# Twelve weight blocks of the second layer's modulation map, taken from TensorE to ScalarE and GpSimd

### What is the reference?

```python
def modulation(cvec, w_mod, b_mod):
    m = (jax.nn.silu(cvec) @ w_mod + b_mod)[..., None, :]
    return jnp.split(m, MOD_CHUNKS, axis=-1)          # w_mod: 1024 x 6144 for each layer, two vectors (c_ctx, c)

def layer(x, cvec, p, ctx):
    sh1, sc1, g1, sh2, sc2, g2 = modulation(cvec, p['w_mod'], p['b_mod'])
    h = rmsnorm(x, p['norm1_g']) * (1.0 + sc1) + sh1
    mix, ctx_tensors = token_mixers(h, p, ctx)
    x = x + g1 * mix
    h = rmsnorm(x, p['norm2_g']) * (1.0 + sc2) + sh2
    x = x + g2 * (jnp.square(jax.nn.relu(h @ p['w_mlp1'])) @ p['w_mlp2'])
    return x, ctx_tensors
```

### What does the change do?

Twelve `mod1` blocks (4 to 15) leave the unit order; of the four rounds woven into the MLP only one stays, behind unit 23 (the round ahead of unit 0 stays too). Their weights are loaded into the three places of `xbuf` (`factor_loaded`). For each block ScalarE multiplies the weights by the conditioning value of their row, for both vectors (`part_rows`), GpSimd adds four such blocks up and then folds the halves (`part_sum`), and TensorE takes the column sum (`part_products`) behind units 19, 35 and 51. The first of these loads stands behind MLP unit 1's, after the first `sum_w` load, and SyncE waits there for `x_wo` (the end of the first layer's attention residual), as `xbuf` must be free. `mod_columns`, `mod_rows` and `modulation` of the first third move from the second quarter to the fourth, and seven of the twelve `late_w` loads to units 56 to 63.

```diff
-LATE_AFTER = {6 + 4 * e: e for e in range(LATE)}
+LATE_AT = [6 + 4 * e for e in range(5)] + [56, 57, 58, 60, 61, 62, 63]
+LATE_AFTER = {j: e for e, j in enumerate(LATE_AT)}
...
-NEXT_MOD = {6 * n + 5: range(MOD_GAP + 4 * n, MOD_GAP + 4 * n + 4) for n in range(4)}
+NEXT_MOD = {23: range(MOD_GAP, MOD_GAP + 4)}
+PRODUCT_SUMS = {16 * n + 19: n for n in range(3)}
...
-        mods = run(l + 1, "mod1", 16) + run(l + 1, "mod2", 4, SUM_BLOCKS) if l + 1 < DEPTH else []
+        mods = run(l + 1, "mod1", 4) + run(l + 1, "mod2", 4, SUM_BLOCKS) if l + 1 < DEPTH else []
...
+        part_sum, part_new = arena_s[:, 512:2560], arena_s[:, 2560:4608]
...
                             .then_inc(sum_loaded[p % SUM_PLACES], 16)
+                        if p == 0:
+                            sp.wait_ge(x_wo, KT)
+                        if p >= TT:
+                            sp.wait_ge(parts_ready, p - TT + 1)
+                        c0 = (p // 4 + 1) * 512
+                        sp.dma_start(xbuf[:, p % TT, :].rearrange("p (k n) -> p k n", k=2),
+                                     w_mod_r[k0:k0 + 256, c0:c0 + 512].rearrange("(k p) n -> p k n", p=P))\
+                            .then_inc(factor_loaded[p % TT], 16)
...
+                def part_products(n):
+
+                    pe.wait_ge(parts_added, 4 * (n + 1))
+                    for q in range(4):
+                        v, a = q % 2, 256 * (q // 2)
+                        ins = nc.tensor.matmul(seg_ps[32 * q:32 * q + 32, 0, a:a + 256], hot[:, 27 - 4 * n - v:59 - 4 * n - v],
+                                               part_sum[:, 512 * v + a:512 * v + a + 256], start=False, stop=n == 2,
+                                               skip_group_check=True)
+                    ins.then_inc(parts_read, 1)
...
-                        if l + 1 < DEPTH and (q, j) == (1, 9):
+                        if l + 1 < DEPTH and 16 * q + j in PRODUCT_SUMS:
+                            part_products(PRODUCT_SUMS[16 * q + j])
+                        if l + 1 < DEPTH and (q, j) == (3, 7):
                             mod_columns(l + 1, 0)
...
+                def part_rows(q, b):
+
+                    p = 4 * q + b
+                    act.wait_ge(factor_loaded[p % TT], 16 * (p // TT + 1))
+                    if b and 4 * q + b > 1:
+                        act.wait_ge(parts_added, 4 * q + b - 1)
+                    elif q:
+                        act.wait_ge(parts_read, q)
+                    for k in range(2):
+                        for v in range(2):
+                            a = 1024 * k + 512 * v
+                            ins = nc.scalar.activation((part_new if b else part_sum)[:, a:a + 512],
+                                                       xbuf[:, p % TT, 512 * k:512 * k + 512], ACT.Copy,
+                                                       scale=csil[:, v, 2 * b + k:2 * b + k + 1])
+                    ins.then_inc(parts_ready, 1)
...
                         ahead("mlp", 16 * q + 8 + 2 * b + 1)
+                        if l + 1 < DEPTH and q < 3:
+                            part_rows(q, b)
...
                 if l + 1 < DEPTH:
+                    for q in range(3):
+                        for b in range(1, 4):
+                            pool.wait_ge(parts_ready, 4 * q + b + 1)
+                            if 4 * q + b > 1:
+                                pool.wait_ge(parts_added, 4 * q + b - 1)
+                            nc.gpsimd.tensor_tensor(part_sum, part_sum, part_new, ALU.add).then_inc(parts_added, 1)
+                        pool.wait_ge(parts_added, 4 * q + 3)
+                        nc.gpsimd.tensor_tensor(part_sum[:, 0:1024], part_sum[:, 0:1024], part_sum[:, 1024:2048], ALU.add)\
+                            .then_inc(parts_added, 1)
                     square_sum(l + 1, 0)
```

More of the change, by code:

```diff
@@ L341, in backbone_step @@
             modrows[at] = arena_s[:, 4096 + 4 * PPW:4096 + 4 * PPW + 512]
-        late_w = [arena_s[:, a:a + 1024] for a in (512, 1536, 2560, 3584, 4608, 6240)] + [xbuf[:, t, :] for t in range(TT)]
-        early_w = late_w[0:6] + [bc_cm[:].rearrange("p j t -> p (j t)")[:, 0:1024],
+        spare_w = [arena_s[:, a:a + 1024] for a in (512, 1536, 2560, 3584, 4608, 6240)]
+        early_w = spare_w + [bc_cm[:].rearrange("p j t -> p (j t)")[:, 0:1024],
                                  dts[:].rearrange("p i n -> p (i n)")[:, 0:1024]]
-        late_w += [arena_g[:, T:T + 1024], bc_cm[:].rearrange("p j t -> p (j t)")[:, 0:1024],
-                   dts[:].rearrange("p i n -> p (i n)")[:, 0:1024]]
+        late_w = spare_w[4:6] + [arena_g[:, T:T + 1024], bc_cm[:].rearrange("p j t -> p (j t)")[:, 0:1024],
+                                 dts[:].rearrange("p i n -> p (i n)")[:, 0:1024]]
+        late_w += [xbuf[:, t, :] for t in range(TT)] + spare_w[0:4]
+        part_sum, part_new = arena_s[:, 512:2560], arena_s[:, 2560:4608]
         sum_w = [arena_g[:, 4 * T + 1024 * s:4 * T + 1024 * s + 1024] for s in range(SUM_PLACES)]
@@ L442, in backbone_step @@
                           sem("ysq_ready"), sem("yn_ready"), sem("ytrans"), sem("ssd_hi"), sem("ssd_ready"))
-        gate_ready, gated_ready, merged_step, merged_full, m_hi, m_ready = (sem("gate_ready"), sem("gated_ready"),
-                          sem("merged_step"), sem("merged_full"), sem("m_hi"), sem("m_ready"))
+        gate_ready, gated_ready, merged_full, m_hi, m_ready = (sem("gate_ready"), sem("gated_ready"),
+                          sem("merged_full"), sem("m_hi"), sem("m_ready"))
         scaled_ready, relu_ready, hid_hi, hid_ready = sem("scaled_ready"), sem("relu_ready"), sem("hid_hi"), sem("hid_ready")
         ysum_ready = sem("ysum_ready")
-        shift_hi, first_row = sem("shift_hi"), sem("first_row")
+        shift_hi = sem("shift_hi")
         late_loaded, pre_ready = sem("late_loaded"), sem("pre_ready")
@@ L450, in backbone_step @@
         sum_loaded = [sem(f"sum_loaded{s}") for s in range(SUM_PLACES)]
+        factor_loaded = [sem(f"factor_loaded{t}") for t in range(TT)]
+        parts_ready, parts_added, parts_read = sem("parts_ready"), sem("parts_added"), sem("parts_read")
         block_summed, sum_read = sem("block_summed"), sem("sum_read")
@@ L458, in backbone_step @@
         kv_out, out_staged, out_stored, ytm_done = sem("kv_out"), sem("out_staged"), sem("out_stored"), sem("ytm_done")
-        dve_link, pool_link, kvd_ready, act_free = sem("dve_link"), sem("pool_link"), sem("kvd_ready"), sem("act_free")
+        dve_link, pool_link, kvd_ready = sem("dve_link"), sem("pool_link"), sem("kvd_ready")
         block = ctx.enter_context(nc.Block())
@@ L719, in _ @@
                     params_in(l + 1)
-                    later = [("mod1", i) for i in range(16)] + [("mod2", i) for i in range(SUM_BLOCKS, 32 - MOD_START - LATE)]
+                    later = [("mod1", i) for i in range(4)] + [("mod2", i) for i in range(SUM_BLOCKS, 32 - MOD_START - LATE)]
                     for name, i in later[0:MOD_GAP]:
@@ L745, in _ @@
                             sp.wait_ge(state_out, 64)
+                        if e == 5:
+                            sp.wait_ge(parts_ready, 12)
+                        if e == 8:
+                            sp.wait_ge(parts_read, 3)
                         k0, c0 = (l + 1) * D + (i % 4) * 256, (i // 4 + 4) * 512
@@ L844, in mod_products @@
                         ins = nc.tensor.matmul(dst[at:at + 32, :], c4[:, a:a + 32], w[:, k, :], start=i < 2,
-                                               stop=i >= (14 if name == "mod1" else 30), skip_group_check=True)
+                                               stop=i >= ((2 if of else 14) if name == "mod1" else 30), skip_group_check=True)
                     return ins
@@ L1306, in mod_rows @@
                     name = ("mod1", "mod2")[part]
-                    if of * 2 + part:
+                    if of * 2 + part == 2:
+                        act.wait_ge(parts_read, 3)
+                    elif of * 2 + part:
                         done(name, (15, 31)[part], of=of)
@@ L1641, in _ @@
                     for b in range(4):
-                        if l + 1 < DEPTH and (q, b) == (1, 3):
+                        if l + 1 < DEPTH and (q, b) == (3, 3):
                             mod_rows(l + 1, 0)
@@ L2245, in _ @@
                     for b in range(4):
-                        if l + 1 < DEPTH and (q, b) == (1, 2):
+                        if l + 1 < DEPTH and (q, b) == (3, 0):
                             modulation(l + 1, 0)
```

### What did one profiled run look like?

The page is one execution under the profiler, slowest core; times in us unless marked ns, Lnnn a source line. Parts: engine busy times, 40 slices in busy tenths (PEclk is TensorE's granted clock), DMA queues, the critical chain, the costliest instruction groups (busy, mean ns, idle before and its releaser), DMA issues.

```text
span 1409.6 us, 21236 instructions
## 1 busy us (share of the span) xinstructions
PE 1391.2 (99%) x8369; PEld 1288.5 (91%) x8369; DVE 928.6 (66%) x1531; ACT 669.5 (47%) x1249; POOL 126.0 (9%) x102
## 2 busy tenths in 40 slices
PE   6999999999999999999999999999999999999998
PEld 4889888888999999999988998899889999999998
DVE  6677666775566676767666876688737675656463
ACT  4647554453635424252536575454444453435251
POOL 0001202330001000000010011052200100000000
PEclk9999999999999999999999999999999999999999
DMA  9665427765346677754335432356343434443431
GB/s 357 204 207 174 148 76 239 222 205 172 119 137 225 205 231 271 238 160 149 122 94 179 124 108 87 90 171 203 118 137 114 126 119 124 131 120 128 127 120 45
DMA packets 191193, 222.99 MB, mean 158 GB/s; under 512 B 11262, under 2 KB 156790, under 8 KB 191094
## 3 DMA queue, kind: packets, MB, share of 16 engines
q1 hardware_dynamic: 191094, 221.64, 49.7%
HBM read 217.58 MB, written 4.03 MB: 157 GB/s over the span
## 4 chain that ended last, share of the span: by engine, by line
PE 95%; DMA 2%; DVE 2%; SPq 0%; ACT 0%; issue 0%; POOL 0%; ACTq 0%; DVEq 0%
PE bank L800 26%; PE bank L802 25%; PE bank L801 25%; PE bank L820 2%; PE bank L821 2%; PE bank L822 2%; PE bank L844 1%; PE seg_ps L1008 1%; PE y_ps L1029 1%; DMA dts<-in_w_mod_dram 1%; PE y_ps L1019 1%; PE seg_ps L844 1%; DMA back_rows<-acs_rows 1%; PE y_ps L1128 1%; PE seg_ps L1128 1%; PE seg_ps L956 0%
## 5 line engine op out<-in xcount | busy, mean ns | idle before, releaser
L1702 DVE TENSOR_TENSOR wlo<-raw,whi 128x1024 fp32r<-128x1024 f32 (+1 forms) x288 | 354.9, 1240 | 201.6 <-ACT whi L1264 199.7
L800 PE MATMUL bank<-ahi,whi 128*128 128x384 f32 (+1 forms) x1280 | 445.0, 348 | 0.0
L1264 ACT CAST whi<-raw 128x1024 fp32r<-128x1024 f32 (+1 forms) x288 | 296.2, 1036 | 297.8 <-PE bank L802 207.0
L802 PE MATMUL bank<-ahi,wlo 128*128 128x384 f32 (+1 forms) x1280 | 432.8, 338 | 0.0
L801 PE MATMUL bank<-alo,whi 128*128 128x384 f32 (+1 forms) x1280 | 432.5, 338 | 0.0
L800 PE MATMUL bank<-bhi,whi 128*128 128x384 f32 x768 | 263.1, 343 | 1.6 <-DVE tb L1998 1.6
L802 PE MATMUL bank<-bhi,wlo 128*128 128x384 f32 x768 | 259.5, 338 | 0.0
L801 PE MATMUL bank<-blo,whi 128*128 128x384 f32 x768 | 258.5, 337 | 0.0
L800 PEld LDWEIGHTS bank<-ahi,whi 128*128 128x128 f32 x1280 | 241.8, 189 | 17.9 <-issue 15.7
L801 PEld LDWEIGHTS bank<-alo,whi 128*128 128x128 f32 x1280 | 240.9, 188 | 3.5 <-issue 2.9
L802 PEld LDWEIGHTS bank<-ahi,wlo 128*128 128x128 f32 x1280 | 240.1, 188 | 0.0
(11 more groups left out here) (295 smaller groups left out, 1433.4 us busy)
## 6 DMA issues: line engine op xcount, KB each, us to landing
raw<-in_w_mlp_dram SPq DMA_DIRECT2D x128, 512.0 KB, 3.6
raw<-in_w_in_dram SPq DMA_DIRECT2D x104, 512.0 KB, 3.9
raw<-in_w_mod_dram SPq DMA_DIRECT2D x64, 512.0 KB, 6.2
raw<-in_w_ssd_o_dram SPq DMA_DIRECT2D x16, 512.0 KB, 3.4
raw<-in_w_out_dram SPq DMA_DIRECT2D x16, 512.0 KB, 3.4
arena_g<-in_w_mod_dram SPq DMA_DIRECT2D x13, 512.0 KB, 4.9
arena_s<-in_w_mod_dram SPq DMA_DIRECT2D x12, 512.0 KB, 6.1
ahead_rows<-acs_rows SPq DMA_DIRECT2D x12, 512.0 KB, 5.5
```

The source lines that it names most:

```text
L800: nc.tensor.matmul(dst, uh[:, k, tm_cols(m)], hi[k0 + k], start=first and k == 0, stop=False)
L802: ins = nc.tensor.matmul(dst, ul[:, k, tm_cols(m)], hi[k0 + k], start=False, stop=last and k == 3)
L1264: nc.scalar.copy(dst, src).then_inc(hi_ready, 1)
L1702: nc.vector.tensor_tensor(rest, full, top.bitcast(F32), ALU.subtract).then_inc(lo_ready, 1)
```

### How fast was the old version?

| | |
|---|---|
| median of 3 runs | 1411.14 us (1410.72 to 1411.78) |
| profiled execution, time and span | 1411.4 us, 1409.6 us |
| TensorE busy | 1391.2 us (99%), 95% of the chain that ended last |
| VectorE, ScalarE, GpSimd busy | 928.6, 669.5, 126.0 us (66%, 47%, 9%) |
| `whi` cast of a unit on ScalarE, `wlo` on VectorE (mean) | 1036 ns, 1240 ns |
| GpSimd add, 128x1024 and 128x384 f32 (mean) | 2052 ns, 1073 ns |
| 512 KB load into `raw` from w_mlp, issue to landing (median) | 3.6 us |
| DMA in the span's first fortieth | 357 GB/s, engines 0.9 busy |
| DMA from 560 to 590 us (first MLP) | 244 GB/s, engines 0.77 busy; VectorE busy 21.81 of 30 us, TensorE 30.00 |

### What was expected?

TensorE, busy 30.00 of 30 us in the first MLP, was taken as the bound: 6.1 us of rounds out, 2 us of sums in, so 4.1 gained, and 3.3 given back waiting at unit 2: 1410.3 us, range 1407.3 to 1413.6.

### What happened to the run time?

The kernel now needs 1.6% more time.

The changed kernel takes 1433.85 us (1433.15 to 1434.92, 4 runs) against 1411.46 us before (4 runs): a ratio of 1.0161, 95% interval 1.0149 to 1.0174. It is 22.4 us slower. The span of the profiled execution went from 1409.6 to 1431.3 us.

What follows compares the result with a forecast made beforehand.

Steps and rivals of the forecast that it cites:

- have idle engines and whole MLP units of slack: First MLP: ScalarE's multiplications and GpSimd's adds, about 4 us each, were expected to put nothing on the path.
- The size of an add: GpSimd's adds in the MLP: about 4 us each, worked out from 2.05 us for half the size.
- The wait at the MLP's start: MLP unit 2: SyncE's stop and five loads ahead make its weights ready near 457.3, so TensorE waits about 3.3 us.
- TensorE's own saving: TensorE's queue, first MLP: three rounds out, 6.1 us, three column sums in, 2 us; 4.1 us gained, alone 1407.0 us.
- A sum: TensorE's queue in the first MLP: each of three added column sums, right behind sums that stay, costs about 0.7 us.
- The way to the slower side: MLP start: landing some 2 us later also delays rows, banks and unit 5; wait about 8 us, 1415 us; slower 0.13.

### Why was the prediction wrong?

Forecast were 1410.3 us with a range from 1407.3 to 1413.6; measured were 1433.85 us.

**The main cause: GpSimd's adds stop VectorE.** The prediction said that ScalarE's multiplications and GpSimd's adds "have idle engines and whole MLP units of slack" and that nothing of them would be on the path. That step failed. GpSimd was idle, but its adds are paid by VectorE: each of them, over 2048 columns, takes 4.6 us, and a VectorE instruction that reads two SBUF operands and starts within it does not move until it ends (a weight remainder of 1.23 us took 5.66). In a quarter of the MLP this held VectorE up by 14.1 us ahead of one remainder. VectorE's idle time took up 1.8 us of that and its lead 7.7 (in the kernel before, this remainder was done that long before TensorE needed it). For the rest TensorE waited, 4.5 us in each of three quarters, and in the first of them it then ran 15 steps at half clock, another 2.3 us. With GpSimd's adds cut to 8 columns, and all loads and multiplications kept, the ratio to before fell from 1.0161 to 1.0014, by 20.7 us, to a time of 1412.18 us, within the forecast range; the whole change costs 22.4. The size of an add was forecast nearly right (about 4 us, measured 4.6); what it was set against was wrong: the slack of GpSimd, not of VectorE. VectorE's slack stood on the page: it was busy 21.81 of 30 us. As an estimate by that rate, it has some 6.6 us free in the 24.2 us from the start of a quarter's first add to the end of its fold, and three adds and a fold add up to 16.6 us.

That GpSimd can stop VectorE could be read in the trace before. A remainder is 1225 ns in the median and 2444 at most, and the longest one starts inside an add of GpSimd (timeline of all engines of the kernel before, in the first layer's mixer):

```profile
227.42 1.90 POOL L2333 TENSOR_TENSOR back_rows<-back_rows,dts 128x1024 f32<-128x1024 f32 x1 [63.86 <-DVE dts L2052]
227.96 2.44 DVE L1702 TENSOR_TENSOR wlo<-raw,whi 128x1024 fp32r<-128x1024 f32 x1 [0.61 <-ACT whi L1264]
```

GpSimd ends at 229.32, VectorE 1.08 us later. The prediction looked at the mean, 1240 ns, in which a few such cases vanish.

The Trainium skill says this outright: "SBUF — State Buffer", section "Who interferes with whom", has it that a VectorE instruction with two SBUF inputs contends with a GpSimd instruction that reads SBUF. The same page of the Trainium skill, section "Summary: rules for kernel authors", adds that of such a pair the one that issues second blocks fully until the first is done. The trace agrees, with 5.66 us for the remainder; and on the other side VectorE's adds with one operand in PSUM took their 0.74 us within an add of GpSimd.

**The wait at the MLP's start: the mechanism was right, its price too small.** The prediction said that SyncE's stream would stop for the residual, that five loads would then go out ahead of unit 2's weights, and that TensorE would wait 3.3 us for them. It did, for 4.6 us in the profiled run and 3.1 to 4.0 in other runs with the same loads: the weights had landed by 455.9 where 454.9 was forecast, and TensorE was there nearly 1 us sooner than in the kernel before. What the sum left out is the half clock behind the wait: nine steps in 3.05 us instead of 1.58. With GpSimd's adds cut to 8 columns, moving these loads behind unit 6 brought the time from 1412.18 to 1405.71 us: the wait and what follows it cost 6.5 us, not 3.3.

**TensorE's own saving was right.** Three rounds of matmuls out and three column sums in were put at 4.1 us. With both costs taken away (adds of 8 columns, and the loads behind unit 6) the kernel takes 1405.71 us against 1410.25 before, ratio 0.9968 (0.9956 to 0.9980): 4.5 us. A sum costs some 0.44 us, where 0.7 had been assumed: from the ordinary matmul ahead to the second one behind, one sum alone takes 1.11 us and two in a row 1.55, since the gaps around them are there only once.

So the adds cost 20.7 us and the start 6.5, and TensorE's queue gives back 4.5. These three are differences between the same few kernels, so it is no proof that they add up to about 22.4. An estimate from rows of the traces stands apart from them: three times 6.8 for the adds' waits and the slow steps behind them, 6.1 for the start (4.6 and 1.5), less 4.8 for the queue (three rounds of 2.05 out, three sums of 0.44 in), is 21.7 us, and the spans of the two profiled executions differ by 21.7. The way to the slower side that the prediction named (a landing 2 us later that drags the next units along, 1415 us) was not what happened.

What stays open: why the wait at the start differs between kernels with the same loads (3.1 to 4.6 us), and what the change is worth with its sums complete and both costs taken away. The kernel of 1405.71 us leaves the sums of the twelve blocks out, and no run joined whole sums in pieces with the loads behind unit 6.

### What carries over to other kernels?

In this kernel, GpSimd's work left VectorE alone only where VectorE was idle, or read no more than one operand from SBUF. So charge GpSimd's time to VectorE's slack in that stretch (16.6 us of adds delayed VectorE by 14.1), set what slack doesn't cover against the lead of VectorE's results over TensorE (7.7 us here), and look in the old trace for the longest instance of a VectorE instruction, not its mean. If the work must be there, try it in pieces: with four adds of 512 columns for each of 2048 the same change took 1411.59 us (ratio to before 1.0009) instead of 1433.85 (1.0161). And a wait put into a queue that issues all loads in order is paid by the loads behind it, plus the steps at half clock that follow the stop.

### What did the runs show of the hardware?

- A hold lasts until the instruction that came first has ended, in both directions. VectorE's longest 512-column product took 5.18 us instead of 0.75, and GpSimd's fold that came while a product of VectorE's was at work took 2.68 us, where an add of the same size took 1.90 us in the kernel before.
- GpSimd's f32 add over 128x2048 took 4.60 to 4.65 us. The Trainium skill, "GPSIMD Engine Reference", section "Elementwise — side-by-side cycle accounting", has 4497 ns for this size; the trace agrees within 4%.
- With the adds cut, the engines took turns: each of the 36 pieces took 1.63 us on average, and VectorE's products 1532 ns instead of 747. Its remainders were not delayed (1206 ns): where a piece met one, the remainder was already running and the piece waited (the piece that starts at 517.75, beside a remainder that ends at 518.63, took 2.02 us).
- After TensorE had stood still for 4.5 us the granted clock was 0.50 for about 5 us of work, and after the wait of 4.6 us at the start for about 3 us.
